# Moving one matmul operand by 128 bytes in SBUF

### What does this kernel compute?

```python
def rmsnorm(x, g): ...

def first_block(x, ...):
    for i in range(DEPTH):
        h = rmsnorm(x, g_pre[i])
        uz = h @ w_in[i]                  # 2048 -> 2 x 4096
        y = pool_mixer(...) if i == 0 else rglru(causal_depthwise_conv(...), ...)
        o = (y * silu(z)) @ w_out[i]
        x = x + rmsnorm(o, g_post[i])
        gate = sigmoid(rmsnorm(x, g_ple_in[i]) @ w_ple_gate[i])
        x = x + rmsnorm((p[i] @ w_ple[i]) * gate, g_ple_out[i])
    return x

def hybrid_layer(x, ...):
    proj = rms_norm(x, norm_g) @ w_in     # to all branches and their gates
    y_a, y_b, y_c = mla_branch(...), sgu_branch(...), gla_branch(...)
    merged = sum(g[:, :, i] * (y @ w_branch[i]) for i, y in ((0, y_a), (1, y_b), (2, y_c)))
    return x + merged @ w_out
```

### Which lines change?

Two tensors of 32 floats (128 bytes) in each partition, which no instruction reads or writes, are allocated in front of `xs` and behind it. `xs` then begins at byte 50432, a multiple of 256; everything allocated behind it moves by 256 bytes, and everything ahead of it stays.

```diff
         raw = sb("raw", [P, SLOTS, UNIT])
         w_hi = sb("w_hi", [P, SLOTS, UNIT], F32R)
         w_lo = sb("w_lo", [P, SLOTS, UNIT], F32R)
+        sb("xs_offset", [P, 32])
         xs = sb("xs", [P, ND, 2 * T], F32R)
+        sb("val_offset", [P, 32])
         val = sb("val", [P, 4, T])
         act = sb("act", [P, 4, T])
```

### Where does the old version spend its time?

How to read it: one execution, slowest core, us unless ns; L and a number is a source line. 1 busy time by engine, 2 the same in 40 slices (tenths; PEclk the granted TensorE clock), 3 DMA queues, 4 the chain that set the end, 5 groups by cost and what they waited for, 6 DMA issues and landing times.

```text
span 3589.3 us, 67572 instructions
## 1 busy us (share of the span) xinstructions
PE 3488.4 (97%) x28820; PEld 3467.5 (97%) x28820; DVE 2320.8 (65%) x3030; ACT 1664.7 (46%) x2090; POOL 806.4 (22%) x844
## 2 busy tenths in 40 slices
PE   8999999989999999998899999999998999999999
PEld 8999999989999999898899999999998999999999
DVE  7766754668878745666767755555547767655554
ACT  4334444553378645544444444444444444444443
POOL 3831210113356400202413200000004323100000
PEclk9999999999999999999999999999998999999999
DMA  6555565445555654554343455555553434555555
GB/s 209 183 183 185 184 215 197 144 147 200 183 171 182 215 192 155 170 166 150 119 151 132 145 190 183 188 187 190 174 169 125 151 129 143 171 184 188 186 188 177
DMA packets 168780, 619.31 MB, mean 173 GB/s; under 512 B 18720, under 2 KB 19360, under 8 KB 168096
## 3 DMA queue, kind: packets, MB, share of 16 engines
q1 hardware_dynamic: 165888, 602.23, 50.0%
q10 hardware_dynamic: 2592, 12.75, 1.0%
HBM read 610.71 MB, written 4.19 MB: 171 GB/s over the span
## 4 chain that ended last, share of the span: by engine, by line
PE 87%; DVE 6%; ACT 3%; POOL 2%; issue 2%; DMA 0%; ACTq 0%; POOLq 0%; SPq 0%; DVEq 0%
PE banks L488 25%; PE banks L494 25%; PE banks L489 25%; PE pm L494 1%; PE pm L488 1%; PE pm L489 1%; DVE w_lo L1162 1%; ACT w_hi L812 1%; POOL win L1829 1%; PE pm L578 1%; PE ms_bank L517 1%; DVE wide L1184 1%; PE pm L535 1%; DVE wide L1183 1%; PE pm L536 0%
## 5 line engine op out<-in xcount | busy, mean ns | idle before, releaser
L1162 DVE TENSOR_TENSOR w_lo<-raw,w_hi 128x1024 fp32r<-128x1024 f32 x1144 | 1479.8, 1298 | 978.6 <-ACT w_hi L812 955.6
L812 ACT ACTIVATE w_hi<-raw 128x1024 fp32r<-128x1024 f32 x1144 | 1202.5, 1056 | 1116.0 <-PE banks L494 1052.4
L488 PE MATMUL banks<-xs,w_hi 128*128 128x256 f32 x5344 | 1334.6, 287 | 6.0 <-DVE gated L1523 5.0
L489 PE MATMUL banks<-xs,w_hi 128*128 128x256 f32 x5344 | 1323.0, 285 | 0.0
L488 PEld LDWEIGHTS banks<-xs,w_hi 128*128 128x128 f32 x5344 | 1033.9, 193 | 7.5 <-DVE gated L1523 5.4
L489 PEld LDWEIGHTS banks<-xs,w_hi 128*128 128x128 f32 x5344 | 1034.8, 194 | 0.5
L494 PE MATMUL banks<-xs,w_lo 128*128 128x256 f32 x5344 | 759.2, 284 | 5.9 <-DVE w_lo L1162 5.9
L494 PEld LDWEIGHTS banks<-xs,w_lo 128*128 128x128 f32 x5344 | 696.5, 193 | 6.3 <-DVE w_lo L1162 6.3
L488 PE MATMUL banks<-inner,w_hi 128*128 128x256 f32 x1408 | 334.0, 278 | 6.2 <-POOL inner L1769 3.9
L489 PE MATMUL banks<-inner,w_hi 128*128 128x256 f32 x1408 | 333.5, 278 | 0.0
L488 PEld LDWEIGHTS banks<-inner,w_hi 128*128 128x128 f32 x1408 | 266.9, 190 | 6.6 <-POOL inner L1769 4.1
(11 more groups left out here) (302 smaller groups left out, 4656.1 us busy)
## 6 DMA issues: line engine op xcount, KB each, us to landing
raw<-weights SPq DMA_DIRECT2D x1144, 512.0 KB, 3.3
wide<-x_in ACTq DMA_DIRECT2D x4, 512.0 KB, 8.8
wide<-x_in ACTq DMA_DIRECT2D x1, 2048.0 KB, 7.9
x_scratch<-wide ACTq DMA_DIRECT2D x1, 2048.0 KB, 9.3
wide<-x_scratch ACTq DMA_DIRECT2D x1, 2048.0 KB, 7.8
out_x<-wide SPq DMA_DIRECT2D x3, 512.0 KB, 6.3
w_st<-w_s ACTq DMA_DIRECT2D x2, 512.0 KB, 5.0
b_st<-b_s ACTq DMA_DIRECT2D x2, 512.0 KB, 6.8
```

Of the source, the lines that this page charges most:

```text
L488: nc.tensor.matmul(bank, w_hi[:, slot, w], x[:, 0:T], start=(k + t == 0), stop=False)
L489: nc.tensor.matmul(bank, w_hi[:, slot, w], x[:, T:2 * T], start=False, stop=False)
L812: nc.scalar.activation(w_hi[:, slot, :], raw[:, slot, :], ACT.Copy).then_inc(hi_done, 1)
L1162: nc.vector.tensor_tensor(w_lo[:, slot, :], raw[:, slot, :], w_hi[:, slot, :].bitcast(F32), ALU.subtract).then_inc(lo_done, 1)
```

### What were the times without the change?

| | |
|---|---|
| time, median of three | 3592.67 us |
| the profiled execution's own time | 3591.09 us |
| its span | 3589.3 us |
| mean granted TensorE clock | 0.983 of full speed |
| TensorE matmul busy | 3488.4 us (97%), 28820 instructions |
| VectorE busy | 2320.8 us (65%) |
| ScalarE busy | 1664.7 us (46%) |
| GpSimd busy | 806.4 us (22%) |
| DMA moved | 619.31 MB, mean 173 GB/s |
| chain that ended last, by engine | PE 87%, DVE 6%, ACT 3%, POOL 2% |

### Did it help?

Run time stayed within half a per cent, down by 0.35%.

The kernel with the change takes 3580.0 us (median of 8 runs, 3571.44 to 3591.77) against 3592.94 us before (median of 8, 3587.67 to 3597.38): ratio 0.9965, 95% interval 0.9951 to 0.998. It is faster by 13 us, where 219 us were forecast. The profiled execution took 3578.55 us at a mean granted clock of 0.983, as before.

What follows compares the result with a forecast made beforehand. The prediction took TensorE to bound the kernel, busy for 97% of the span. It summed 3592.67 - 234 (faster `xs` matmuls) + 15 (gains not reaching the end) to about 3374 us, range 3340 to 3476.

Steps and rivals of the forecast that it cites:

- TensorE bounds the kernel: Whole kernel: TensorE is busy for 97% of the span, nearly all float32r matmuls of 256 columns, issued back to back.
- The 15 us taken off for VectorE and late weights: Convolution stretch, VectorE busy 78.84 of 90 us, gives at most 11 us; late weights will show: 15 us less gain.
- the difference between 120.0 ns with `xs` and 113.3 ns with `merged`: Matmuls of same shape, type, weights and clock: the gap was put down to `xs` 128, `merged` 64 bytes past 256.
- the law drawn from these two points: Moving operand: a quarter of a cycle for each byte past a multiple of 256; 256 cycles, 106.7 ns at offset 0.
- 17568 matmuls at 13.3 ns less, 234 us: Matmuls on `xs`, 5344 + 512 of each of three kinds: each 13.3 ns less at offset 0, 234 us in all.
- The fallback: Matmuls on `xs`: if aligned they only reach the 113.3 ns of `merged`, the gain is 117 us, time 3475 us.
- The rival that the prediction named: `xs` then differs from weights within 256 bytes: if each matmul costs 6.7 ns more, about 3710 us; chance of slower 0.03.

### Why was the prediction wrong?

The main cause of the measured outcome: the pace of these matmuls hangs on how far the moving operand begins from its weights, counted within 256 bytes, and the change moved `xs` from one poor distance (0 bytes, 120.0 ns) to another (128 bytes, 118.7 ns). That was worth 22.2 us over its 17,568 matmuls. Over the kernel before, the changed one and six with other unused bytes (place of the moving operand minus place of `w_hi` and `w_lo`, within 256):

| distance | pace, ns | seen in |
|---|---|---|
| 0 | 120.0 | `xs` before; both shifted together by 64; `inner` put in step with the weights, in two ways |
| 128 | 118.7, in two stretches of some 20 us 120.0 | `xs` with the change; `inner` with the weights moved by 64, with `xs` moved too or not |
| 64 | 117.9, in a few stretches 113.3 | `xs` moved by 64 alone |
| 192 | 113.3 or 117.9 | `inner` and `merged` before, nearly all at 113.3; `xs` moved by 192, and `xs` at a multiple of 256 with the weights 64 behind, mostly 113.3; `xs` with the weights alone moved by 64, mostly 117.9 |

That it is the distance and not the place was shown by moving the weights alone by 64 bytes: `xs` and `inner` kept their places within 256 bytes (both moved by 256), `xs` went from 120.0 ns to 117.9 in most stretches and 113.3 in the others, and `inner` from 113.3 to 118.7. With `xs` and the weights both moved by 64, `xs` stayed at 120.0. And with `xs` at a multiple of 256, as in the change, but the weights moved too, it ran at 113.3 ns for long stretches.

- That TensorE bounds the kernel was right: its busy time fell by 15.4 us and the span by 12.5. The 15 us taken off for VectorE and late weights were hardly put to the test, since so little was gained; where `xs` was moved by 192 bytes and TensorE's busy time fell by 100.1 us, its idle time rose by 17.1 us, about what the prediction took off for a larger gain.
- That the difference between 120.0 ns with `xs` and 113.3 ns with `merged`, in the same shapes at the same clock, comes from addresses was right. Moving `inner`, `merged` and the tensors beside them by 64 bytes, into step with the weights, cost 47 us (3639.39 against 3592.43 us).
- The step that failed is the law drawn from these two points: 16 extra cycles at 64 bytes past a multiple of 256, 32 at 128, hence none at 0, as if the front part of a line had to be streamed. At 0 `xs` ran at 118.7 ns, about 285 cycles, not 256; at 192 it ran at 117.9 where the law gives 304 cycles, 126.7 ns. Two points fit any line, and both operands differed in a second way, their distance from the weights. So the term "17568 matmuls at 13.3 ns less, 234 us" should have read 1.3 ns less, 23 us; the trace shows 22.2 us.
- The fallback, that an aligned operand at least reaches the 113.3 ns of `merged` (3475 us), rested on the same reading and failed with it. The measured time lay above the range, whose upper end was that case.
- The rival that the prediction named, 6.7 ns more for each matmul once operand and weights differ in their place, was right as a mechanism, that the pace depends on the relation between the two, and wrong in sign here. It was set aside because `merged` "differs from the weights too and is the faster": that showed one good distance, not that every distance is good.
- Not foreseen: part of the gain was given back by `inner`, which the change moved by 256 bytes and so left at distance 192. From about 1228 to 1394 us it ran at 117.9 ns in place of 113.3, and its matmuls took 7.3 us more in all, against the 22.2 us less of `xs`. Distance 192 has two paces. The 256 bytes are not the reason: with `xs` moved by 192 or by 64 bytes instead, `inner` and the weights stood at the same addresses as with the change, and this stage ran at 113.3. The stage keeps its pace from its start to its end. What picks it was not tried and stays open; each stage follows a short wait whose length differs between the kernels, but that was only looked at.

What inside the memory or the engine makes the distance matter is open as well; the runs show the effect on the pace alone. The Trainium skill, page "SBUF — State Buffer", section "A bandwidth-pool intuition that's wrong (but worth ruling out)", lists the weight load as having a second read port that is independent of the moving operand's. Moving the weights alone by 64 bytes made `inner` slower by 5.4 ns a matmul and `xs` faster by 2.1 or 6.7, so the pace of this kernel is not independent of where the two stand to each other, and the measurement decides; whether they meet at a port no run shows. The Trainium skill, page "TensorE: Matmul & The Clock Gate", section "Back-to-back issue gap", says that the spacing in a stream of weight loads and matmuls is set by both; the trace agrees in so far as the pace changed when only the weights were moved.

### What carries over to other kernels?

Where TensorE streams short matmuls, each with its own weight load, compare the start-to-start pace of groups that differ only in their operands; a steady gap of a few ns is worth 81 us over 17,568 matmuls (3592.43 to 3511.65 us with `xs` moved by 192 bytes). Then try the distance between moving operand and weights, not the alignment of either, and move one tensor at a time, since every operand that shares the weights is affected when the weights move. A law drawn from two points is a guess; give its range the case that it fails altogether.

### What did the runs show of the hardware?

- Four distances within 256 bytes gave four paces for the same float32r matmul of 256 columns at a granted clock of 1.00: 120.0 ns at 0, 118.7 at 128 (120.0 for some 20 us at a time), 117.9 or 113.3 at 64 and 192. These are 288, 285, 283 and 272 cycles of 2.4 GHz.
- Both sides of the weights have the same two paces, in different shares: a moving operand 64 bytes behind them (distance 64) ran nearly always at 117.9 ns (1852 undisturbed sequences of eight matmuls, against 57 at 113.3), one 64 bytes in front (distance 192) mostly at 113.3 in two kernels (1539 against 364, and 1373 against 417) and mostly at 117.9 in a third (1189 against 660). Whether the side itself counts is open.
- At distance 192 a whole stage of 160 us can run in either pace, in kernels whose places within 256 bytes are the same for that operand (1410 against 1361 matmuls from 1240 to 1400 us), and even in kernels where operand and weights stand at the same addresses.
- A further 256 bytes made no difference where both were seen: distances of 0 and 256 within 512 bytes both ran at 120.0 ns, 448 and 192 both at 113.3.
- No distance tried came below 113.3 ns. Distances that are not multiples of 64 bytes were not tried, and `w_hi` and `w_lo` were always moved together.
